# More places for weight loads late in the projection stage, and a shorter sum of squares at the start of a decoder layer on eight cores

### What is the reference?

```python
xn = rmsnorm(x, attn_norm_g)                       # x: 256 x 2048, float32
proj = xn @ w_in                                   # 2048 x 12144: latents, NSA q, three k/v pairs, gates
y_mla = MLA(cq, ckv, kr) @ w_proj_mla              # low-rank q/k/v, 16 heads, causal
k_c = compress_blocks(kc, ...)                     # 32-token blocks, flattened @ w1 (6144 x 768), gelu, @ w2
v_c = compress_blocks(vc, ...)                     # the same with w1 4096 x 512
y_nsa = NSA(q_nsa, k_c, v_c, ks, vs, kw, vw) @ w_proj_nsa
h = x + (sig(g_mla) * y_mla + sig(g_nsa) * y_nsa) @ w_out
out = h + (silu(rmsnorm(h, ffn_norm_g) @ w_ffn_gate) * (hn @ w_ffn_up)) @ w_ffn_down
```

### What does the change do?

- GpSimd waits for no vector at the start. It makes `xS` piece by piece, and adds the squares of x over the eight pieces (`x_add`, seven additions of 128 x 640). The vectors are spread after the means of x are done.
- TensorE sums the squares with 4 products in place of 16.
- Three rooms are new: 3 units at 18 KB, from the last unit of keys and values to the first evicted tile of compressed keys; 1 unit at 64 KB, from the turning of the compressed keys to the first feed-forward tile; 3 units at 32 KB, from the last use of `fk` to the first unit of `w_proj_mla`.
- `kc_in` is cut into two halves, one at 64 KB and one at 32 KB, where it was one block at 56 KB. The room of 2 units at 56 KB now ends at the last unit of keys and values, and no longer at the end of the first `kc` tile.
- The two evictions into `kc_in` now also wait for the turning of the latents whose memory they overwrite.

```diff
-ROOM_KB = (None, 72, 32, 0, 116, 36, 56, 108)
+ROOM_KB = (None, 72, 32, 0, 116, 36, 56, 108, 18, 64, 32)
...
-    x_sums = sc.add(phase0[X_SUMS_AT], 0, Step("x_sums", ("x_summed", "x_rows"), of=x_steps[-1], squares=x_squares[-1]))
+    x_adds = [sc.add(phase0[per * q], 0, Step("x_add", ("x_added",), of=x_squares[q], q=q)) for q in range(1, X_PIECES)]
+    x_sums = sc.add(phase0[X_SUMS_AT], 0, Step("x_sums", ("x_summed", "x_rows"), of=x_adds[-1]))
...
         [(UNIT, (sc.x_means, "x_meant"))],
+        [(3 * UNIT, (kv_units[-1], "used"))],
+        [(UNIT, *[(t, "filled") for t in joined(kc_turns)])],
+        [(3 * UNIT, (fk_last, "used"))],
         [(HI_LATE, (mla_uk_last, "used")), (HI_COLS - HI_LATE, (kv_units[-1], "used"))],
...
-    sc.room_ends = {5: vc_last, 6: kc_last, 7: gate_last}
+    sc.room_ends = {5: vc_last, 6: vc_last, 7: gate_last, 8: fk_first, 9: up_first, 10: start}
...
-        kc_in = over("kc_in", [P, TT, GROUPS, 2 * P], F32, 56)
+        kc_in = [over(f"kc_in{n}", [P, TT, 2, 2 * P], F32, kb) for n, kb in enumerate((64, 32))]
...
                 elif k == "done_kc":
                     act.wait_ge(sem["used"], s.past(s["tile"].last, "used"))
+                    for d in s["dead"]:
+
+                        act.wait_ge(sem["filled"], s.past(d, "filled"))
...
-            nc.gpsimd.memset(ones[:], 1.0)
+            nc.gpsimd.memset(ones[:, 0:2, :], 1.0)
+            nc.gpsimd.memset(ones[:, 2:4, :], 0.0)
...
-            pool.wait_ge(rows_in, 16 * len(spreads))
-            for name, dst, row in spreads:
-                nc.gpsimd.partition_broadcast(dst, row, channels=CROWS if name == "biases" else P)
-                fence()
-            nc.gpsimd.memset(eps[:], EPS).then_inc(rows_spread, 1)
             for s in sc.walk("pool"):
                 k = s.kind
-                if k == "x_piece":
+                if k == "x_add":
+
+                    pool.wait_ge(sem["x_sq"], s.past(s["of"], "x_sq"))
+                    if s["q"] > 1:
+                        fence()
+                    nc.gpsimd.tensor_tensor(x_sq[:, 0:PIECE, :], x_sq[:, 0:PIECE, :], x_sq[:, quarter(s["q"]), :], ALU.add).then_inc(sem["x_added"], 1)
+                elif k == "x_piece":
...
                     nc.gpsimd.memset(eps[:], EPS).then_inc(sem["x_rstd"], 1)
+
+                    pool.wait_ge(rows_in, 16 * len(spreads))
+                    for name, dst, row in spreads:
+                        nc.gpsimd.partition_broadcast(dst, row, channels=CROWS if name == "biases" else P)
+                        fence()
+                    nc.gpsimd.memset(eps[:], EPS).then_inc(rows_spread, 1)
...
-                    pe.wait_ge(sem["x_sq"], s.past(s["squares"], "x_sq"))
-                    pe.wait_ge(sem["x_own"], s.past(s["of"], "x_own"))
-                    for c in range(KD):
-                        row = c % 4 * (P // 4)
-                        ins = nc.tensor.matmul(X_ROWS[row:row + P // 4, :], ones[:], x_sq[:, c, :], start=c < 4, stop=c >= KD - 4, skip_group_check=True)
+                    pe.wait_ge(sem["x_added"], s.past(s["of"], "x_added"))
+                    for n in range(4):
+                        row = n * (P // 4)
+                        ins = nc.tensor.matmul(X_ROWS[row:row + P // 4, :], ones[:, n, :], x_sq[:, n % PIECE, :], start=True, stop=True, skip_group_check=True)
                     ins.then_inc(sem["x_summed"], 1)
```

More of the change, by code:

```diff
@@ L136 @@
                "cmp_normed h_ms h_rstd x_lo x_ms gains",
-        "pool": "lat_rstd k_rstd k_roped q_roped q_ready flat_made cmp_rstd h_pow x_own x_rstd",
+        "pool": "lat_rstd k_rstd k_roped q_roped q_ready flat_made cmp_rstd h_pow x_own x_added x_rstd",
         "pe": "used filled scored turned valued x_summed x_meant"}.items():
@@ L432, in schedule @@
         t = kv_tile(wide(O_KC + slot * 2 * DK, 2 * DK))
-        sc.empty(t, "done_kc", "act", slot=slot)
-        if slot == 0:
-            kc_last = t.last
+        kc_done = sc.empty(t, "done_kc", "act", slot=slot)
+        kc_done.about["dead"] = lat_turns[-1:]
     t = kv_tile(wide(O_VC, GROUPS * DV))
@@ L452, in schedule @@
     scaled = sc.add(t.last, 5, Step("lat_scale", ("lat_scaled",), which="q", of=ms))
-    lat_turns.append(sc.fill(t.last, LAT_TURN, "turn_lat_q", "act", [("cq", c) for c in range(RANK // P)], of=scaled))
+    kc_done.about["dead"] = [sc.fill(t.last, LAT_TURN, "turn_lat_q", "act", [("cq", c) for c in range(RANK // P)], of=scaled)]
     gate_steps = {}
@@ L472, in schedule @@
     sc.fill_banks = (6, 7, 4, 5)
-    for c in range(3):
-        turns = [sc.fill(vc_last, 1 + c, "turn_kc", ("act", "dve")[g // 2], c=c, g=g, of=vc_done) for g in range(0, GROUPS, 2)]
-        flats[c] = sc.add(vc_last, FLAT_AT + c, Step("flat", ("flat_made",), which=f"k{c}", of=turns, dead=lat_turns))
+    kc_turns = [[sc.fill(vc_last, 1 + c, "turn_kc", ("act", "dve")[g // 2], c=c, g=g, of=vc_done) for g in range(0, GROUPS, 2)] for c in range(3)]
+    for c, turns in enumerate(kc_turns):
+        flats[c] = sc.add(vc_last, FLAT_AT + c, Step("flat", ("flat_made",), which=f"k{c}", of=turns, dead=joined(kc_turns)))
     turns = [sc.fill(vc_last, 4, "turn_vc", ("act", "dve")[g // 2], g=g, of=vc_done) for g in range(0, GROUPS, 2)]
@@ L650, in schedule @@
         ff += gate.units + up.units
+        if n == 0:
+            up_first = up.last
         sc.empty(gate, "done_ff_gate", "own", n=n)
@@ L673, in schedule @@
     fk_last = [u for u in cmp_units if u["tile"].lhs == "fk"][-1]
+    fk_first = [u for u in cmp_units if u["tile"].lhs == "fk" and u["last"]][0]
     x_done = [(x_steps[-1], "x_lo"), (x_squares[-1], "x_sq"), (x_steps[-1], "x_own")]
@@ L759, in build @@
         eps = sb("eps", [P, 4])
-        ones = sb("ones", [P, P // 4])
+        ones = sb("ones", [P, 4, P // 4])
         share = sb("share", [P, 1])
@@ L1012, in _ @@
                     act.wait_ge(sem["used"], s.past(s["tile"].last, "used"))
+                    for d in s["dead"]:
+                        act.wait_ge(sem["filled"], s.past(d, "filled"))
                     for t in range(TT):
                         x = ps[s["tile"].banks[t]][:, 0:2 * DK].rearrange("p (g n) -> p g n", g=2)
-                        dst = kc_in[:, t, 2 * s["slot"]:2 * s["slot"] + 2, :]
+                        dst = kc_in[s["slot"]][:, t, :, :]
                         copy(dst[:, :, 0:DK], x, scale=rx[:, t:t + 1])
@@ L1722, in _ @@
                         for t in range(TT):
-                            ins = turn(fill_two(s)[:, j, t * P:(t + 1) * P], kc_in[:, t, s["g"] + j, c0:c0 + P])
+                            ins = turn(fill_two(s)[:, j, t * P:(t + 1) * P], kc_in[s["g"] // 2][:, t, j, c0:c0 + P])
                     ins.then_inc(sem["filled"], 1)
```

### What does the profiler show before the change?

The page is one execution under the profiler, slowest core; times in us unless marked ns, Lnnn a source line. Parts: engine busy times, 40 slices in busy tenths (PEclk is TensorE's granted clock), DMA queues, the critical chain, the costliest instruction groups (busy, mean ns, idle before and its releaser), DMA issues.

```text
span 947.2 us, 10788 instructions; the slowest of 8 cores (942.6 to 947.2 us)
## 1 busy us (share of the span) xinstructions
PE 806.8 (85%) x4186; PEld 433.3 (46%) x4186; DVE 273.9 (29%) x556; ACT 245.4 (26%) x545; POOL 101.0 (11%) x191
## 2 busy tenths in 40 slices
PE   8999999999999999999999999666665666666665
PEld 5766668767766457686455433111111111111111
DVE  6425434443332344644444212111111111011000
ACT  7432242434332334443234211100000000000000
POOL 2300001511000433344000000000000000000000
PEclk9999999999999999999999999999999999999999
DMA  8999899999999999999999999999999999999996
GB/s 267 327 296 331 278 339 339 335 336 342 324 299 343 319 341 340 328 339 339 329 344 346 331 337 346 346 331 344 347 341 334 345 345 343 331 349 345 337 340 227
DMA packets 49978, 312.59 MB, mean 330 GB/s; under 512 B 5700, under 2 KB 5829, under 8 KB 20552
## 3 DMA queue, kind: packets, MB, share of 16 engines
q1 hardware_dynamic: 49696, 311.36, 97.4%
q10 hardware_dynamic: 232, 0.56, 0.3%
HBM read 311.63 MB, written 0.26 MB: 329 GB/s over the span
## 4 chain that ended last, share of the span: by engine, by line
PE 53%; DMA 39%; issue 3%; POOLq 1%; DVE 1%; ACT 1%; POOL 1%; DVEq 0%; SPq 0%; ACTq 0%
PE ps L1654 22%; DMA more_raw<-w_half 20%; DMA raw<-w_half 10%; PE ps L1644 8%; DMA whi_raw<-w_half 7%; PE ps L1646 7%; PE ps L1645 7%; PE ps L1772 3%; PE ps L1626 3%; PE ps L1809 2%; DMA more_raw<-w_shared 2%; POOLq L1478 1%; POOL xS L1513 1%; PE ps L1715 0%; PE ps L1649 0%
## 5 line engine op out<-in xcount | busy, mean ns | idle before, releaser
L1654 PE MATMUL ps<-more_raw,hS 128*64 128x512 f32 x416 | 101.5, 608 | 55.4 <-DMA more_raw<-w_half 53.9
L1644 PE MATMUL ps<-whi,xT_hi 128*128 128x384 f32 (+2 forms) x320 | 118.6, 371 | 4.6 <-DVE wlo L1190 3.5
L1646 PE MATMUL ps<-whi,xT_lo 128*128 128x384 f32 (+2 forms) x320 | 116.0, 362 | 0.0
L942 ACT ACTIVATE tmp<-ps 64x512 f32<-64x512 f32 (+2 forms) x71 | 33.3, 469 | 280.2 <-PE ps L1654 279.7
L1654 PEld LDWEIGHTS ps<-more_raw,hS 128*64 128x64 f32 x416 | 26.8, 137 | 124.7 <-DMA more_raw<-w_half 68.3
L1644 PEld LDWEIGHTS ps<-whi,xT_hi 128*128 128x128 f32 x320 | 60.0, 188 | 24.9 <-issue 10.8
L1654 PE MATMUL ps<-raw,hS 128*64 128x512 f32 x192 | 47.4, 614 | 27.3 <-DMA raw<-w_half 26.0
L1190 DVE TENSOR_TENSOR more_wlo<-more_raw,whi 128x768 fp32r<-128x768 f32 (+2 forms) x48 | 50.4, 1084 | 66.0 <-ACT whi L942 65.7
L1190 DVE TENSOR_TENSOR wlo<-raw,whi 128x1024 fp32r<-128x1024 f32 (+3 forms) x52 | 50.2, 995 | 54.0 <-ACT whi L942 53.9
L1645 PE MATMUL ps<-more_wlo,xT_hi 128*128 128x384 f32 (+2 forms) x176 | 63.0, 358 | 0.0
L1646 PEld LDWEIGHTS ps<-whi,xT_lo 128*128 128x128 f32 x320 | 60.1, 188 | 6.2
(11 more groups left out here) (272 smaller groups left out, 1083.5 us busy)
## 6 DMA issues: line engine op xcount, KB each, us to landing
more_raw<-w_half SPq DMA_DIRECT2D x74, 1024.0 KB, 33.1
raw<-w_shared SPq DMA_DIRECT2D x52, 1024.0 KB, 13.8
more_raw<-w_shared SPq DMA_DIRECT2D x45, 1024.0 KB, 15.2
raw<-w_half SPq DMA_DIRECT2D x34, 1024.0 KB, 33.1
more_raw<-w_shared SPq DMA_DIRECT2D x29, 768.0 KB, 12.2
raw<-w_shared SPq DMA_DIRECT2D x24, 768.0 KB, 12.9
whi_raw<-w_half SPq DMA_DIRECT2D x17, 1024.0 KB, 33.4
whi_raw<-w_shared SPq DMA_DIRECT2D x7, 1024.0 KB, 16.5
```

Source lines behind the costliest of these rows:

```text
L942: return nc.scalar.activation(dst, src, ACT.Copy, **kw)
L1644: nc.tensor.matmul(dst, x_hi, w_hi, start=first and not (shared and t), stop=False, skip_group_check=shared)
L1646: ins = nc.tensor.matmul(dst, x_lo, w_hi, start=False, stop=last, skip_group_check=shared)
L1654: ins = nc.tensor.matmul(dst, x, w_hi, start=c0 + c < 2, stop=c0 + c >= tile.chunks - 2, skip_group_check=True)
```

### How long did it take before?

| what | value |
|---|---|
| time, median of 3 runs | 949.98 us (949.03 to 950.18) |
| the profiled execution's time | 948.96 us |
| its span, slowest core | 947.2 us (cores 942.6 to 947.2) |
| TensorE busy | 806.8 us, 85% |
| VectorE / ScalarE / GpSimd busy | 273.9 / 245.4 / 101.0 us |
| DMA moved | 312.59 MB, mean 330 GB/s |
| TensorE clock granted, mean of the core | 0.997 |

### What was expected?

The prediction took the end to be set by how far the loads have come at 325 us; 3.7 us from the start plus 2 us from rooms, 5.7 of 8.6 us idle, gave 944.3 us, between 941 and 948.5.

### Faster or slower?

The edit hardly moved the run time (+0.36%).

The changed kernel took 953.7 us, median of 18 runs, against 949.56 us for the kernel before in 18 runs on the same chip: ratio 1.0036, 95% interval 1.0029 to 1.0044. It is 0.4% slower where 0.6% faster was forecast. In six of the changed kernel's 18 runs some cores showed a lower granted clock and the time was 14 us longer or more; the ratio leaves them out, and the other twelve have a median of 953.0 us, so the growth is about 3.5 us. The profiled execution's spans are 947.8 to 953.0 us over the cores (before: 942.6 to 947.2 us).

A forecast was written before the change was run, and what follows sets the result against it.

The forecast's parts named there:

- The view that the end is set by how far the loads have come at 325 us: Chain goes to the DMA from 325.3 us; only DMA time left idle before, some 8.6 us together, can be won.
- TensorE runs 3.7 us earlier: From 41 us on TensorE, and the loads with it, run 3.7 us earlier, filling most gaps at 60 and 100 us.
- That their result would be ready in time: At the start, last squares ready at 28.1 us; with one addition per piece the sum should be ready in time.
- The idle before the sum and the shorter sum: Before 41 us: TensorE's 1.98 us idle goes, and its 2.36 us sum of squares falls to about 0.6 us.
- The new rooms (stretches of SBUF for the loads) worth 2 us: Rooms at 56 KB and 18 KB let loads run ahead between 235 and 325 us, winning 2 of 3.3 us.
- The DMA's gap at 260 us: Part of the DMA gaps between 235 and 325 us, which hold 3.3 us; 2 us of them to be won.
- the room at 32 KB: It opens where the DMA is already full, and brings nothing.
- The feared way to a slower end: Late-spread vectors put VectorE's gains step before its weight splits; TensorE starves near 70 us, for 952 us; slower overall 0.06.

### Why was the prediction wrong?

**The main cause.** GpSimd's seven additions of 128x640 (squares of x, added so that TensorE has 4 products to do in place of 16) slow VectorE while it makes the second parts of the weights and of x, which TensorE waits for at the start. With the additions, VectorE's split of 128x512 takes 1109 ns on average before 31 us; with the same additions cut to 8 of 320 columns it takes 720 ns. TensorE, which had 5.7 us of idle from 8 to 40 us, has 1.6 us then, and reaches its first products with `xS` (the core's own tokens) at 44.8 us in place of 51.3 us (medians of cores). The time moves with it: with the short additions the kernel takes 0.9964 of the kernel before, with the full ones 1.0036, each against the kernel before on the same chip. With the start alone changed, additions included and the rooms as before, it took 1.0044. Cores at full clock on the experiments' chip say the same without a ratio: over the cores with a mean clock above 0.99, in all runs, the median span was 945.3 us in the kernel before, 949.5 us with the start alone changed and 942.8 us with the short additions.

What the Trainium skill says in "GPSIMD Engine Reference", Specifications, bears on this: GpSimd shares its SBUF interfaces with VectorE, with contention where VectorE's instructions have two SBUF inputs or run in a 2-port mode. The traces agree: the split reads two tensors, and takes 1109 against 720 ns, while ScalarE's copy of the same 128x512 stays at 618 to 620 ns.

**The view that the end is set by how far the loads have come at 325 us, and this by TensorE: right.** The chain goes to the DMA at 324.9 us after, at 325.3 us before, and the DMA share is 1.00 from there to 900 us in both. TensorE's pace before it decides: where its first products with `xS` start later than before (51.3 against 49.4 us, medians of eight cores) the kernel is slower, where they start earlier (44.8 us, or 46.6 us with only the vectors spread later) it is faster. The loads follow. Summed over the DMA packets of the traces, the median core had moved 104.4 MB by 325 us in the kernel before and 103.5 MB in the changed one; with the start alone changed it was 103.5 MB too, with the rooms alone 104.2 MB, and with the short additions 105.7 MB on the six cores at full clock.

**The step that failed: TensorE runs 3.7 us earlier, with the additions at no cost to it.** That their result would be ready in time was right, the last addition ends at 28.9 us. But what they cost was read only from when their result is needed, not from what runs beside them. With them TensorE comes to its first products with `xS` 1.9 us later than before (51.3 against 49.4 us); with their data taken away, 4.6 us earlier (44.8 us), a swing of 6.5 us that the sum had no term for. The 3.7 us themselves, an idle of 2 us and a shorter sum, were sound. The rest of the 4.6 us is VectorE too: moving the vectors' spreading away from the start speeds up its splits (750 to 697 ns), and TensorE came 2.8 us earlier with that move alone, where the idle it removes was 2 us. The trace before had a hint: while GpSimd spread a vector, VectorE's splits took 1.2 us each, and 0.64 us each later. In the kernel before (timeline):
```profile
16.61 1.97 POOL L1503 PARTITION_BROADCAST biases<-bias_row  x1 [0.16 <-issue]
...
14.52 2.33 DVE L1190 TENSOR_TENSOR wlo<-raw,whi 128x512 fp32r<-128x512 f32 x2
16.78 2.34 DVE L1206 SCALAR_TENSOR_TENSOR xT_lo<-x_raw,gcols,xT_hi 128x256 fp32r<-128x256 f32 x2
...
21.04 1.28 DVE L1190 TENSOR_TENSOR wlo<-raw,whi 128x512 fp32r<-128x512 f32 x2
```

**The idle before the sum and the shorter sum: right.** 1.98 us of waiting for GpSimd's xS are gone; 4 products take 0.74 us where 0.6 us was forecast and 16 took 2.36 us.

**The new rooms (stretches of SBUF for the loads) worth 2 us: not borne out.** With only the rooms changed the kernel took 0.9991 (0.9978 to 1.0004) of the time before. The DMA's gap at 260 us went away as forecast, but 3.3 us of idle came up between 300 and 315 us. The DMA's idle was moved, not removed. By the plan two rooms end at the unit of weights with whose use the new one begins, which would explain it; that was not tested. Of the room at 32 KB alone nothing was measured.

**The feared way to a slower end was another one.** It was that VectorE's gains step stalls on the late vectors. They are spread by 64 us, and TensorE's idle on VectorE near 73 us is 0.6 us in both kernels (core 4).

**What stays open.** TensorE's delay at 50 us is 1.9 us in the median (0.5 to 4.2 us over the cores), and the time grew by about 3.5 us. The 0.9 MB that the median core was behind at 325 us are 2.7 us at 340 GB/s; why 1.9 us of TensorE became 2.7 us of loads isn't known. After 325 us the loads ran at 339.3 GB/s against 340.0 (medians of the cores), which over 575 us would be 1.3 us. One profile of each can't tell whether that comes from the change or is variation between runs; no run was made for it. And no run kept the 4 products with neither the additions' work nor the new rooms, so the shorter sum has no time of its own.

### What carries over to other kernels?

Before work is moved to GpSimd, look at what VectorE does in the same stretch and whether TensorE waits for it: seven additions of about 1.7 us that nobody waited for cost TensorE 6.5 us at the start, by way of VectorE. Moving GpSimd's broadcasts (the spreading of the vectors) out of such a stretch is by itself a small gain: 0.9982 of the time (0.9969 to 0.9996), and on cores at full clock a median span of 941.7 against 945.3 us. And DMA idle has to be summed over the whole stretch, not over the window that was mended; it is worth a look whether a new room opens only where others end.

### What did the runs show of the hardware?

- VectorE's 128x512 float32 operation with two inputs took 0.69 us alone and mostly 1.3 to 1.7 us while GpSimd added 128x640; two of 128x256 took 0.87 us together alone, and 2.3 us beside the additions. GpSimd's addition of 128x640 took 1.53 to 2.05 us.
- Beside GpSimd's broadcasts stand long pauses: 13.5 us of nothing before the first multiplication behind them in the kernel before, 7.75 us from the means to the first broadcast in the one after. What fills them the profile doesn't show.
- On the slowest core of the kernel after, the granted clock of TensorE read 0.59 from 30 to 33 us and 0.84 from 33 to 36 us, that is 1.2 GHz in place of 2.4 GHz for some 3.4 us, after a stretch (26 to 30 us) in which TensorE had been busy 2.2 of 4 us; from 36 us it was 1.00 again. Six cores stayed at 1.00 from 10 to 35 us, had VectorE just as slow (splits of 1037 to 1281 ns) and TensorE's idle at 5.7 to 7.4 us, so the clock adds to that core's delay and isn't its cause.
